# Weights split in signalled pieces of 512 columns, upper and lower part in turn; output projections wait for pieces

### What does this kernel compute?

```python
# x: [1, 512, 1024] float32, model width 1024
def first_block(x, ...):
    for i in range(2):
        h = rms_norm(x, ...)
        x = x + (ssd_gla_layer(h, ...) if i == 0 else mla_layer(h, ...))
        x = x + swiglu(rms_norm(x, ffn_norm[i]), w_gate[i], w_up[i], w_down[i])

def ssd_gla_layer(h, w_in, ..., w_out):
    proj = h @ w_in
    z, xbc, dt_raw, q, k, v, g, gk_low = split(proj)
    y_ssd = ssd_mixer(z, xbc, dt_raw, ...)      # state-space mixer, 16 heads
    y_gla = gla_mixer(q, k, v, g, gk_low, ...)  # gated linear attention, 4 heads
    return concatenate([y_ssd, y_gla]) @ w_out  # [2048, 1024]: the output projections

def mla_layer(h, ...):    # latent projections, 16 heads of causal attention
    return o @ w_o

def swiglu(h, w_gate, w_up, w_down):            # hidden width 2816
    return (silu(h @ w_gate) * (h @ w_up)) @ w_down

def second_block(x, ...):                       # the same frame, other mixers
    # layer 0: x + retention(h) (output weights [2048, 1024]), then swiglu
    # layer 1: x + stick_breaking(h) (output weights [1024, 1024]), then swiglu

def reference(x, ...):
    return second_block(first_block(x, ...), ...)
```

### What was edited?

GpSimd now works piece by piece: cast 0, cast 1, subtraction 0, cast 2, subtraction 1, cast 3, subtraction 2, subtraction 3. Each cast signals a semaphore of its piece (`s_hi[j]`), on which the subtraction of that piece waits; each subtraction but the last signals `s_part[j]`, and the last one signals `s_split` as before. A chunk of fewer than four pieces adds the missing counts by hand. `features2` takes a chunk number in `split`, and then waits ahead of every second row tile for the piece that holds it; `residual`, `residual_begun` and the second chunk of the SSD stage use it in place of the wait for the whole chunk. The projections that use `features`, the first hidden chunk of an FFN half, and `ssd_residual` keep the wait for the whole chunk. In the SSD stage the two products of the second chunk are now made tile by tile together, and VectorE waits for both.

```diff
--- before.py
+++ after.py
@@ -329,8 +329,9 @@
         s_ones = sem("ones_set")
         s_x = [sem(f"x_tile_{k}_loaded") for k in range(KD)]
         s_raw = [sem("chunk_loaded_even"), sem("chunk_loaded_odd")]
-        s_hi = sem("chunk_hi_done")
+        s_hi = [sem(f"chunk_part_{j}_rounded") for j in range(4)]
         s_begun = sem("chunk_split_begun")
+        s_part = [sem(f"chunk_part_{j}_split") for j in range(3)]
         s_split = sem("chunk_split")
         s_used = sem("chunk_used")
         s_sq = sem("square_ready")
@@ -412,9 +413,14 @@
             return product(pe, out_ap, [(*weight(slot, kb, ncols, k, c0, n, base), hi[:, k0 + k, :], lo[:, k0 + k, :])
                                         for k in tiles], ready, tiles[0] > 0, tiles[-1] == kb - 1)
 
-        def features2(pe, banks, slot, ready, hi=h_hi, lo=h_lo, tiles=range(KD)):
+        def part_split(c, k):
+            return (s_part[k // 2], c + 1) if k < 6 else (s_split, c + 3)
+
+        def features2(pe, banks, slot, ready, hi=h_hi, lo=h_lo, tiles=range(KD), split=None):
 
             for k in tiles:
+                if split is not None and k % 2 == 0:
+                    pe.wait_ge(*part_split(split, k))
                 pe.wait_ge(*ready[k])
                 for half, bank in enumerate(banks):
                     wh, wl = weight(slot, KD, 256, k, half * P, P)
@@ -671,6 +677,12 @@
         @block.gpsimd
         def _(pool):
             pool.sem_inc(s_split, 2)
+
+            def low(c, slot, parts, j):
+                pool.wait_ge(s_hi[j], c + 1)
+                pool.tensor_tensor(w_lo[:, slot, parts[j]], raw[:, slot, parts[j]], w_hi[:, slot, parts[j]].bitcast(F32),
+                                   ALU.subtract).then_inc(s_split if j == len(parts) - 1 else s_part[j], 1)
+
             for at, n_pairs, pair in chunk_runs(layers):
                 with pool.Fori(at, at + n_pairs) as i:
                     for slot, width in enumerate(pair):
@@ -678,14 +690,15 @@
                         pool.wait_ge(s_raw[slot], 16 * i + 16)
                         pool.wait_ge(s_used, 2 * i + slot + 1)
                         pool.sem_inc(s_begun, 1)
-                        for piece in pieces(width):
-                            ins = pool.tensor_copy(w_hi[:, slot, piece], raw[:, slot, piece])
-                        ins.then_inc(s_hi, 1)
-                        pool.wait_ge(s_hi, 2 * i + slot + 1)
-                        for piece in pieces(width):
-                            ins = pool.tensor_tensor(w_lo[:, slot, piece], raw[:, slot, piece],
-                                                     w_hi[:, slot, piece].bitcast(F32), ALU.subtract)
-                        ins.then_inc(s_split, 1)
+                        parts = pieces(width)
+                        for j, piece in enumerate(parts):
+                            pool.tensor_copy(w_hi[:, slot, piece], raw[:, slot, piece]).then_inc(s_hi[j], 1)
+                            if j:
+                                low(2 * i + slot, slot, parts, j - 1)
+                        low(2 * i + slot, slot, parts, len(parts) - 1)
+                        for j in range(len(parts), 4):
+                            pool.sem_inc(s_hi[j], 1)
+                            pool.sem_inc(s_part[j - 1], 1)
 
 
         @block.tensor
@@ -747,9 +760,7 @@
 
                 c0, mix = first_chunk[name] + STAGE_CHUNKS[name] - 4 + c, mix_before[name] + 8
                 bank = residual_bank(name, c)
-                if tiles[0] == 0:
-                    chunk_split(c0)
-                features2(pe, (bank, bank + 1), c0 % 2, {k: (s_mix, mix - 7 + k) for k in tiles}, a_hi, a_lo, tiles)
+                features2(pe, (bank, bank + 1), c0 % 2, {k: (s_mix, mix - 7 + k) for k in tiles}, a_hi, a_lo, tiles, c0)
 
             def residual(name, c0, r, mix):
                 left = left_tiles(name)
@@ -758,11 +769,10 @@
                 for c in range(4):
                     begun = left.get(c)
                     if not begun:
-                        chunk_split(c0 + c)
                         pe.wait_ge(s_res, 8 * r + max(2 * c, 2))
                     bank = residual_bank(name, c)
                     features2(pe, (bank, bank + 1), (c0 + c) % 2, ready, a_hi, a_lo,
-                              begun or range(KD)).then_inc(s_used, 1)
+                              begun or range(KD), c0 + c).then_inc(s_used, 1)
 
             def ssd(c0):
                 pe.wait_ge(s_ones, 1)
@@ -778,9 +788,8 @@
                     for i, (a, b) in enumerate(((wh, a_hi[:, k, :]), (wh, a_lo[:, k, :]), (wl, a_hi[:, k, :]))):
                         mm = pe.matmul(ps[0:48, 7, :], a, b, start=(k == 0 and i == 0), stop=(k == KD - 1 and i == 2))
                 mm.then_inc(s_used, 1)
-                chunk_split(c0 + 1)
-                features(pe, ps[:, 2, :], (c0 + 1) % 2, 256, 0, P, hi=a_hi, lo=a_lo).then_inc(s_bcp, 1)
-                features(pe, ps[:, 3, :], (c0 + 1) % 2, 256, P, P, hi=a_hi, lo=a_lo).then_inc(s_used, 1)
+                features2(pe, (2, 3), (c0 + 1) % 2, {k: (s_gl, k + 1) for k in range(KD)}, a_hi, a_lo,
+                          split=c0 + 1).then_inc(s_used, 1)
                 chunk_split(c0 + 2)
                 features(pe, ps[:, 4, :], c0 % 2, 256, 0, P, ready=h_ready("ssd")).then_inc(s_bcp, 1)
 
@@ -1549,7 +1558,7 @@
                     act.wait_ge(s_bs, n + 1)
                     conv_begun(n, 2 + n, 8 + n)
                 conv_out(0, b_t[0], 8)
-                act.wait_ge(s_bcp, 2)
+                act.wait_ge(s_bcp, 1)
                 conv_begun(2, 4, 10)
                 conv_out(1, b_t[1], 9)
                 wait_used(c0 + 2)
@@ -1924,7 +1933,7 @@
                 wait_used(c0)
                 dve.tensor_tensor(ps[0:48, 7, :], ps[0:48, 7, :], norm_rstd[0:48, :], ALU.mult).then_inc(s_dts, 1)
                 norm("ssd")
-                dve.wait_ge(s_bcp, 1)
+                wait_used(c0 + 1)
                 dve.tensor_tensor(ps[:, 2, :], ps[:, 2, :], norm_rstd, ALU.mult).then_inc(s_bs, 1)
                 dve.wait_ge(s_phase, 16 * (phase_order.index("ssd") + 1))
                 dve.wait_ge(s_dt2, 1)
@@ -1933,7 +1942,6 @@
                 settled().tensor_tensor_scan(d_cum[r, :], phase_const("ssd", "reset128")[r, :], d_t1[r, :], 0.0,
                                              ALU.mult, ALU.add)
                 split(c_hi, c_lo, d_cum[r, :]).then_inc(s_cum, 1)
-                wait_used(c0 + 1)
                 dve.tensor_tensor(ps[:, 3, :], ps[:, 3, :], norm_rstd, ALU.mult).then_inc(s_bs, 1)
                 dve.tensor_copy(r_ident, phase_const("ssd", "ssd_ident"))
                 dve.tensor_copy(r_mask, phase_const("ssd", "ssd_mask"))
```

### What did one profiled run look like?

One profiled execution on the slowest core, in us unless ns is written; L12 is line 12 of the kernel. 1 busy time (PEld: TensorE's weight loads), 2 busy tenths in 40 slices (PEclk: granted clock), 3 DMA queues, 4 the chain that ended last, 5 costly groups with the idle time before them and its releaser, 6 DMA issues.

```text
span 2991.6 us, 36415 instructions
## 1 busy us (share of the span) xinstructions
PE 2934.4 (98%) x13796; PEld 2358.1 (79%) x13796; DVE 1235.4 (41%) x1445; ACT 555.0 (19%) x776; POOL 1841.8 (62%) x1822
## 2 busy tenths in 40 slices
PE   8999999999998999999999999999999999999999
PEld 5777887888875777888878888888888777788887
DVE  7666334423344654422433324344133455533231
ACT  4442222000113442000011101210001444310000
POOL 5446556767762335777775575577777443577775
PEclk9999999999998999999999999999999999999999
DMA  3112221222220001223232222222322111122322
GB/s 133 57 57 85 71 71 71 94 96 98 86 97 27 32 28 57 98 82 108 85 126 72 84 99 71 85 86 88 113 90 90 71 53 59 57 98 81 109 89 86
DMA packets 38391, 242.23 MB, mean 81 GB/s; under 512 B 4256, under 2 KB 4512, under 8 KB 16416
## 3 DMA queue, kind: packets, MB, share of 16 engines
q1 hardware_dynamic: 37296, 237.19, 22.5%
q10 hardware_dynamic: 1008, 3.83, 0.4%
HBM read 238.90 MB, written 2.10 MB: 81 GB/s over the span
## 4 chain that ended last, share of the span: by engine, by line
PE 92%; DVE 3%; POOL 2%; ACT 1%; DVEq 1%; DMA 1%; issue 0%; ACTq 0%; SPq 0%; POOLq 0%
PE ps L400 64%; PE ps L422 12%; PE ps L1351 1%; PE ps L1320 1%; PE ps L1135 1%; PE ps L1152 1%; PE ps L1162 1%; POOL w_lo L686 1%; PE ps L1278 1%; PE ps L1337 1%; PE ps L1364 1%; PE ps L701 1%; DVEq L1822 1%; PE ps L1268 1%; PE ps L1123 0%; DMA raw<-weights 0%
## 5 line engine op out<-in xcount | busy, mean ns | idle before, releaser
L682 POOL CAST w_hi<-raw 128x512 fp32r<-128x512 f32 (+1 forms) x909 | 592.4, 693 | 1112.3 <-PE ps L400 883.4
L686 POOL TENSOR_TENSOR w_lo<-raw,w_hi 128x512 fp32r<-128x512 f32 (+1 forms) x909 | 1249.5, 1404 | 20.2
L400 PE MATMUL ps<-h_hi,w_hi 128*128 128x512 f32 x1904 | 757.9, 398 | 15.4 <-DVE h_lo L1833 9.7
L400 PE MATMUL ps<-h_lo,w_hi 128*128 128x512 f32 x1904 | 744.8, 391 | 0.0
L400 PE MATMUL ps<-h_hi,w_lo 128*128 128x512 f32 x1904 | 744.6, 391 | 0.0
L400 PEld LDWEIGHTS ps<-h_hi,w_hi 128*128 128x128 f32 x1904 | 359.9, 189 | 98.9 <-DVE h_lo L1833 10.5
L400 PEld LDWEIGHTS ps<-h_lo,w_hi 128*128 128x128 f32 x1904 | 360.0, 189 | 76.7 <-issue 4.1
L400 PEld LDWEIGHTS ps<-h_hi,w_lo 128*128 128x128 f32 x1904 | 359.5, 189 | 75.7
L400 PE MATMUL ps<-a_hi,w_hi 128*128 128x512 f32 x832 | 325.9, 392 | 4.5 <-DVE a_lo L1833 1.8
L400 PE MATMUL ps<-a_hi,w_lo 128*128 128x512 f32 x832 | 324.4, 390 | 0.0
L400 PE MATMUL ps<-a_lo,w_hi 128*128 128x512 f32 x832 | 324.3, 390 | 0.0
(11 more groups left out here) (291 smaller groups left out, 3598.8 us busy)
## 6 DMA issues: line engine op xcount, KB each, us to landing
raw<-weights SPq DMA_DIRECT2D x169, 1024.0 KB, 4.8
raw<-weights SPq DMA_DIRECT2D x64, 704.0 KB, 4.0
raw<-weights SPq DMA_DIRECT2D x8, 640.0 KB, 3.8
raw<-weights SPq DMA_DIRECT2D x8, 512.0 KB, 3.7
x<-x_in SPq DMA_DIRECT2D x8, 256.0 KB, 5.8
x_out<-x SPq DMA_DIRECT2D x1, 2048.0 KB, 6.3
scr<-phase_ret ACTq DMA_DIRECT2D x1, 1536.0 KB, 7.5
scr<-phase_ssd ACTq DMA_DIRECT2D x1, 640.0 KB, 4.9
```

The lines of the kernel that those rows point to most:

```text
L400: mm = pe.matmul(out_ap, a, b, start=(i == 0 and not begun), stop=(i == n - 1 and ended))
L682: ins = pool.tensor_copy(w_hi[:, slot, piece], raw[:, slot, piece])
L686: ins = pool.tensor_tensor(w_lo[:, slot, piece], raw[:, slot, piece], w_hi[:, slot, piece].bitcast(F32), ALU.subtract)
```

### How fast was the old version?

| | |
|---|---|
| time, median of 3 runs | 2993.97 us (2992.05 to 2994.47) |
| time of the profiled execution | 2993.42 us |
| its span in the trace | 2991.6 us |
| TensorE (PE) busy | 2934.4 us, 98% |
| GpSimd (POOL) busy | 1841.8 us, 62% |
| of it the casts (L682) | 592.4 us, 909 of 693 ns |
| of it the subtractions (L686) | 1249.5 us, 909 of 1404 ns |
| VectorE (DVE) busy | 1235.4 us, 41% |
| ScalarE (ACT) busy | 555.0 us, 19% |
| chain that ended last | PE 92%, DVE 3%, POOL 2%, DMA 1% |

### What was predicted before the run?

The prediction took TensorE, busy for 98% of the span, to set the time, with 9.7 us of idle waits as the whole budget. Sum: 2994.0 - 1.1 = 2992.9 us, predicted as 2993.0 us, range 2989.0 to 2997.0.

### Did it help?

Run time stayed within half a per cent, down by 0.28%.

The changed kernel takes 2984.34 us (median of 8 runs, 2981.81 to 2985.49), the kernel before 2992.56 us (8 runs, 2987.66 to 2994.63). The ratio is 0.9972, with a 95% interval of 0.9961 to 0.9983: faster by 8.2 us, 0.28%. The profiled execution took 2985.25 us, its span is 2983.4 us.

A forecast was written before the change was run, and what follows sets the result against it.

The forecast's parts named there:

- the whole budget: TensorE's idle time for weight chunks: 9.1 us in four waits before features2 plus 0.6 us before other products, 9.7 us.
- the 6.0 us wait: Third GLA output-projection chunk, split whole before TensorE goes on at 469.12 us; by pieces, 1.1 us gained, not 6.
- The step that failed: Third GLA chunk: waits for the second's residual additions until 467.9 us, so starts about 468.0; gain 1.1 us.
- without a gap into the next stage: After the third GLA chunk, TensorE was to run on without idling, so the 1.1 us gain stays.
- The other three waits for GpSimd: First hidden chunk of an FFN half: 3.1 us of waits stay, since the whole chunk is still waited for.
- The products of the second SSD chunk made together: SSD stage: both products end together where they did before, with VectorE still in its norm then.
- the feared slowdown: GpSimd's alternation and signals: 0.8 us more per chunk, 7 us over nine places, 3000 us; slower by over 0.2%: 0.10.

### Why was the prediction wrong?

The prediction was 2993.0 us (2989.0 to 2997.0), 1.1 us less than before; the kernel takes 2984.3 us, against 2992.6 us for the kernel before, 0.28% faster.

**Where to look was right.** It took TensorE's waits for split weights, 9.7 us in all, as the whole budget, and the 6.0 us wait ahead of the third output-projection chunk of the GLA stage as the one that counts. With only that wait put back to the whole chunk, the kernel took 2990.0 us, against 2984.3 us with the change: 5.7 of the 8.2 us. That this wait is gone is the main cause of the result. The traces show it without what differs elsewhere. From the start of the GLA projections to the long run of matmuls in the next FFN the two profiles of the kernel before took 72.5 and 72.3 us, the changed kernel 68.3 us, and the kernel with this one wait put back 73.0 us, so that the wait is worth 4.7 us there; the rest of the 5.7 us is not placed at it.

**The step that failed** is the claim that the third chunk, even by pieces, must wait for VectorE to add the second chunk's products into x, which left 1.1 us of the 6.0. The wait in the code is `s_res >= 8 * r + 4` for this chunk, and VectorE adds 2 to that semaphore at its start; the four are therefore the initial two and the first chunk's two additions. The bank numbers say the same: the four GLA chunks use banks 4, 0, 4 and 6 onward, so the third needs only what the first left. In the trace after, TensorE starts the third chunk at 461.23 us and the second chunk's additions begin at 464.31 us. When the kernel was made to wait for those additions too, TensorE stood idle for 4.4 us, the same stretch took 70.2 us, 1.9 us more than the 68.3 us, and the time was 2987.0 us, 2.7 us more; 1.9 of these 2.7 us are traced to the wait. So even with the wait that the prediction assumed, the stretch is 2.4 us shorter than in the first profile before, and not 1.1: TensorE started the third chunk 1.7 us sooner, counted from the start of the stretch, and the next 144 matmuls took 34.5 us instead of 35.3. No row of the kernel before could show this by itself: a wait names only what came last, and there that was GpSimd.

**Given back on the way, which the prediction did not have.** The third chunk starts 7.9 us sooner, yet the next FFN is under way only 6.1 us sooner, 1.8 us of which had been there already. TensorE overtakes GpSimd: it reaches the first hidden chunk of the FFN, still taken whole, 2.2 us before the split is done. With the third GLA chunk alone by pieces the same thing happens one chunk sooner: a wait of 4.5 us at the fourth, 70.5 us in the stretch, and 2988.1 us. The prediction had said that TensorE would run without a gap into the next stage. Opposite to it works the granted clock. It was 0.77 of full speed on average from 469 to 480 us in the kernel before, behind the 6 us of idle time; in the changed kernel it is 1.00 from 461 to 483 us, and 0.72 for 6 us behind the shorter wait. With casts first and the same waits by pieces, where the idle time came in two gaps of 1.5 and 0.7 us, it stayed at 1.00 and the stretch took 66.7 us. Without the waits, TensorE's work from the third chunk to that FFN took 37.8 us before and 37.4 us after, so the clock gave back 0.4 us. The sum is 7.9 - 1.8 - 2.2 + 0.4 = 4.3 us. These are the rows before:

```profile
463.00:469.00 6.00, 0.08 (x1) 0.00 (x0) 4.90 (x6) 2.16 (x4) 6.00 (x4) 0.86 0.00 0
469.00:480.00 11.00, 10.88 (x38) 8.78 (x39) 3.40 (x4) 0.71 (x2) 9.18 (x9) 0.77 0.32 107
```

and after (us, PE busy, PEld busy, DVE, ACT, POOL, then the clock):

```profile
461.00:472.00 11.00, 11.00 (x50) 8.92 (x49) 9.42 (x9) 3.05 (x6) 11.00 (x10) 1.00 0.27 96
...
483.00:486.00 3.00, 0.77 (x4) 0.47 (x3) 1.93 (x3) 1.99 (x4) 3.00 (x4) 1.00 0.00 0
486.00:492.00 6.00, 6.00 (x20) 4.71 (x20) 1.45 (x2) 0.39 (x1) 6.00 (x6) 0.72 0.48 175
```

The Trainium skill (TensorE: Matmul & The Clock Gate, "What's actually happening") says that idle time lets this clock fall back from 2.4 to 1.2 GHz and activity releases it again; the traces agree, at 0.50 of full speed, the lower of the two, from 910 to 920 us in the changed kernel, behind 9.2 us of idle TensorE.

**The remaining 2.5 us: cause open.** With GpSimd's new order and signals alone, and whole chunks everywhere, the kernel took 2989.9 us, 2.7 us less than before. The traces place this outside the GLA projections, where that kernel took 73.1 us and so gained nothing. In the SSD stage the changed kernel is 1.8 us ahead, but a second profile of the kernel before was 0.9 us ahead of its first there as well, and two kernels with the same SSD stage as the changed one (the third GLA chunk whole; casts first) reach the GLA projections at 433.4 and 433.8 us, against 432.6 us for the changed kernel and 434.4 and 433.5 us before. So its two products made together are not what put it ahead. In the stick-breaking output projection a stretch of 198 matmuls takes 45.2 us in the changed kernel and in four of its five variants, and 46.8 us in both profiles of the kernel before and in the variant whose third chunk waits for the additions, with a lower granted clock at its start (0.72 from 2586 to 2592 us, before). The idle time ahead of it is the same 2.1 us in the kernel before and the changed one. What decides it isn't settled; that a variant with the new order has it too speaks against the order of GpSimd's work as its only cause. Another 0.6 us lies between the MLA and the stick-breaking output projections (1437.1 us in both profiles before, 1436.4 to 1436.6 us with the new order), and no run says why.

**What luck is in the number.** At the start of the MLA stage, behind over 9 us of idle TensorE, the granted clock comes back early in some traces and late in others. With the third GLA chunk alone by pieces, the one profiled run had the early return and gained 4.1 us by it; both profiles before and the one of the changed kernel have the late one. 4.1 us is half of the whole 8.2 us, so single runs, and the spans of single traces, can mislead.

**What held.** The other three waits for GpSimd sit at hidden chunks that still wait whole, and stayed (5.0 - 2.2 = 2.8 us, 3.1 us before). The products of the second SSD chunk made together cost nothing: with them and all other piece waits in place, but the third GLA chunk whole, the time was 0.1 us from the one without any of them. And the feared slowdown, 0.8 us more per chunk for signals and alternation on GpSimd, for which the prediction gave no rows, was not there: GpSimd's busy time grew by 8.2 us in all, 9 ns per piece.

### What carries over to other kernels?

A wait for a count is to be read together with every increment of that semaphore, initial ones above all, and with the buffer or bank that it protects; a misreading by two made a forecast of 1.1 us out of a wait whose removal was worth 5.7 us by the medians. When TensorE is kept from a chunk that is prepared whole, signals for its parts pay only up to the next consumer that still takes its chunk whole: follow the producer some chunks ahead, to where TensorE overtakes it. For a gain of tenths of a per cent, put the one wait back, and compare the stretch around it as well as the time, since both a time and the span of a trace also hold what the granted clock did elsewhere.

### What did the runs show of the hardware?

**VectorE's time hangs on the order of GpSimd's work.** One group of VectorE's, the FFN product of two tiles in SBUF, takes 0.95 us on average in the kernel before:

```profile
L1884 DVE TENSOR_TENSOR scr<-scr 128x512 f32<-128x512 f32 x88 | 83.9, 953 | 14.6 <-ACT scr L1473 2.9
```

in the changed kernel:

```profile
L1893 DVE TENSOR_TENSOR scr<-scr 128x512 f32<-128x512 f32 x88 | 143.5, 1631 | 14.6 <-ACT scr L1482 2.9
```

and with waits by pieces but casts first, 944 ns:

```profile
L1892 DVE TENSOR_TENSOR scr<-scr 128x512 f32<-128x512 f32 x88 | 83.1, 944 | 14.6 <-ACT scr L1481 2.9
```

The instruction is the same. Between the last two kernels only the order differs: whether GpSimd's casts stand in a row or alternate with its subtractions. In the changed kernel the product starts just behind the start of a subtraction, and ends 0.55 us behind its end (start us, us, then as above):

```profile
1228.73 1.29 POOL L683 TENSOR_TENSOR w_lo<-raw,w_hi 128x512 fp32r<-128x512 f32 x1
1228.90 1.67 DVE L1893 TENSOR_TENSOR scr<-scr 128x512 f32<-128x512 f32 x1
```

In the kernel before it starts among the casts:

```profile
1222.62 2.75 POOL L682 CAST w_hi<-raw 128x512 fp32r<-128x512 f32 x4 [2.50 <-PE ps L400]
...
1223.92 0.98 DVE L1884 TENSOR_TENSOR scr<-scr 128x512 f32<-128x512 f32 x1
```

The Trainium skill (SBUF — State Buffer, "Who interferes with whom") says that a VectorE instruction with two SBUF inputs contends with a GpSimd instruction that reads SBUF, over a shared pair of ports that is locked exclusively. The rows agree: a product that meets a subtraction of 1.29 us takes 1.67 us, one that meets casts of some 0.69 us takes 0.98 us. It cost the FFN no time here, as VectorE waits for TensorE there: a run of 744 matmuls takes 168.66 us with either order.

**The granted clock's stretches differ between runs of one kernel.** In the first profile of the kernel before the clock was 0.50 from 41 to 45 us, in the second 0.70, while TensorE ran six matmuls in both (us, PE, PEld, DVE, ACT, POOL, then the clock):

```profile
41.00:45.00 4.00, 3.29 (x6) 1.66 (x6) 3.92 (x5) 0.69 (x1) 2.99 (x2) 0.50 0.00 0
...
41.00:45.00 4.00, 2.62 (x6) 1.32 (x6) 3.92 (x5) 0.69 (x1) 3.21 (x2) 0.70 0.00 0
```

The Trainium skill (TensorE: Matmul & The Clock Gate, "What's actually happening") says that the watch behind this clock runs free of the kernel's start, so that the moment of a transition moves; the two profiles agree, in that the fall comes later in the second.
